# Block compression of a decode step as a two-tap filter with three products for each pair of blocks; sliding-cache copies taken from the input array

### What is the reference?

```python
def compress_blocks(kv, pe, w1, w2):            # for keys and for values
    B, L, KH, D = kv.shape                      # L = 2048 cached rows in 16 pages, KH = 2, D = 64
    c = kv.reshape(B, L // 16, 16, KH, D)       # 128 chunks of 16 rows
    blocks = jnp.concatenate([c[:, :-1], c[:, 1:]], axis=2) + pe[None, None, :, None, :]
    hid = jax.nn.silu(jnp.einsum('bnlkd,ldf->bnkf', blocks, w1))     # 127 blocks, 128 hidden units
    return jnp.einsum('bnkf,fd->bnkd', hid, w2)
...
win = jnp.concatenate([past[1], win_new], axis=1)
return o, rows, win[:, -min(WINDOW, win.shape[1]):]   # the sliding cache is an output too
```

### What was edited?

For each pair of blocks the four products with chunks (two blocks, A and B) become three. With x_e, x_o the even and the odd chunk of a pair and x_e' the even one of the next pair: (A+B) x_o is computed once, A (x_e - x_o) is added to it for the even block, and B (x_e' - x_o) for the odd block. A product now has 128 columns in place of 256, and there are 48 in a sequence in place of 32. VectorE computes A+B once, and for each sequence the two differences; it also adds the products, one operand straight from PSUM, the other a copy of the (A+B) product that ScalarE makes. The first sequence (compressed in the prompt's stretch) keeps the old products. The host packs the chunks of a page as even and odd. The sliding windows are copied from the input array to the output array, after the last sequence's values, when the feed-forward part begins.

```diff
         cab0 = ring[3][:, 0:1024].rearrange("p (k h c) -> p k h c", k=2, h=2)
-        rank = view(ring[3][:, 0:NSLC // 2 * NSLC], NSLC // 2, NSLC)
-        cab = a.take(2, 2, 2 * P)
+        step = view(ring[3], NPAGE, 16, 8)
+        rank = a.take(NSLC // 2, NSLC)
+        msum = a.take(2, P)
         osb = a.take(3, P)
         grt = a.take(36)
-        assert a.lo <= prompt_end
+        wab = [a.take(8, P), view(sbuf[:, TOTAL - 1024:TOTAL], 8, P)]
+        assert a.lo <= prompt_end and prompt_end + SAMPLE_T.size <= TOTAL - 1024
         a.lo = work0
-        chid = a.take(2, 2, P)
+        chid = a.take(2, P, 2)
         kc = a.take(2, P)
         vc = a.take(2, P, rows=NCB)
         vnew = a.take(2, P, rows=DT)
...
                     elif f == "window":
                         sp.wait_ge(so_done, NS)
-                        for b in range(2):
-                            sp.wait_ge(win_stored[b], 16 * (NS // 2))
                     else:
...
                 pages(s, at, page_kv, slice(2 * P, 4 * P), in_pages)
-                if s >= 2:
-                    sp.wait_ge(win_stored[s % 2], 16 * (s // 2))
                 window(s)
...
                 pool.dma_start(mem_out[l], (mkv0, mkv1_tmp)[l]).then_inc(mem_stored, 16)
             tiles_out(pool, "nsa_in", WV)
             pool.dma_start(kv_out, proj[:, CK:WV + 1, :]).then_inc(stored, 16)
+            pool.wait_ge(so_done, NS)
             for s in range(NS):
-                pool.wait_ge(in_pages[s % 2], 16 * (NPAGE + 1) * (s // 2 + 1))
-                pool.dma_start(win_out[s], wcache[s % 2]).then_inc(win_stored[s % 2], 16)
+                pool.dma_start(win_out[s], win_in[s]).then_inc(win_stored, 16)
             for n in (1, 2):
...
             mm = pe.matmul
             w1 = [view(ring[kind], 16, P) for kind in range(2)]
 
-            def compress(s, quarters):
-                if 0 in quarters:
+            def compress(s, kind, products):
+                if (kind, products[0]) == (0, "both"):
                     pe.wait_ge(in_cmp[s % 2], 16 * NPAGE * (s // 2 + 1))
+                    pe.wait_ge(wab_ready, 1)
+                    pe.wait_ge(kvc_ready, s)
+                if (kind, products[0]) == (1, "both"):
                     pe.wait_ge(vnew_ready, s)
-                    pe.wait_ge(kvc_ready, s)
-                if 2 in quarters and s > 1:
-                    pe.wait_ge(seq_done, s - 1)
-                for quarter in quarters:
-                    kind, half = quarter // 2, quarter % 2
+                    if s > 1:
+                        pe.wait_ge(seq_done, s - 1)
+                for product in products:
+                    if product == "even":
+                        pe.wait_ge(diff_ready, 2 * (s - 1) + kind + 1)
+                    to = bank(6 + kind)[:, P * ORDER[product]:P * (ORDER[product] + 1)]
                     for lp in range(8):
-                        last = mm(bank(6 + kind)[:, 2 * P * half:2 * P * (half + 1)], w1[kind][:, 8 * half + lp, :],
-                                  page_cmp[s % 2][:, :, P * kind + 16 * lp:P * kind + 16 * lp + 16],
-                                  start=lp == 0, stop=lp == 7)
-                if 3 in quarters:
-                    last.then_inc(w1_used, 1)
+                        at = 8 * kind + lp
+                        w = dict(both=wab[kind][:, lp, :], even=w1[kind][:, lp, :], odd=w1[kind][:, 8 + lp, :])[product]
+                        x = dict(both=page_cmp[s % 2][:, :, 16 * at + 8:16 * at + 16],
+                                 even=page_cmp[s % 2][:, :, 16 * at:16 * at + 8], odd=step[:, :, at, :])[product]
+                        last = mm(to, w, x, start=lp == 0, stop=lp == 7)
+                if products[-1] == "odd":
+                    last.then_inc((key_done, w1_used)[kind], 1)
 
             def compressed(s):
                 pe.wait_ge(hid_ready, s + 1)
                 for kv in range(NKV):
-                    mm(bank(6)[64 * kv:64 * kv + 64, 0:NCB], C["w2"][:, 0, :], chid[:, 0, kv, 0:NCB],
+                    mm(bank(6)[64 * kv:64 * kv + 64, 0:NCB], C["w2"][:, 0, :], chid[:, 0, 0:NCB, kv],
                        start=True, stop=True)
                 for kv in range(NKV):
-                    last = mm(bank(6)[0:NCB, P + 64 * kv:P + 64 * kv + 64], chid[:, 1, kv, 0:NCB], C["w2"][:, 1, :],
+                    last = mm(bank(6)[0:NCB, P + 64 * kv:P + 64 * kv + 64], chid[:, 1, 0:NCB, kv], C["w2"][:, 1, :],
                               start=True, stop=True)
                 last.then_inc(kvc_done, 1)
...
                 pe.wait_ge(qb_ready, s + 1)
-                pe.wait_ge(cab_ready, s)
+                pe.wait_ge(hsum_ready, 2 * (s + 1))
...
                 if more:
-                    compress(s + 1, (0,))
+                    compress(s + 1, 0, ("both",))
                 importance(s)
                 if more:
-                    compress(s + 1, (1,))
+                    compress(s + 1, 0, ("even", "odd"))
                 turn_window(s)
                 if more:
-                    compress(s + 1, (2,))
+                    compress(s + 1, 1, ("both", "even"))
                 window_values(s)
                 if more:
-                    compress(s + 1, (3,))
+                    compress(s + 1, 1, ("odd",))
                 values(s)
                 if more:
                     compressed(s + 1)
...
+        def hidden_units(act, s):
 
             f = act.activation
             for kind in range(2):
                 act.wait_ge(hsum_ready, 2 * s + kind + 1)
-                last = f(chid[:, kind, :, 0:NCB], sums[:, kind, 0, :].rearrange("p (k c) -> p k c", k=2)[:, :, 0:NCB],
-                         ACT.Silu, bias=pebias[:, kind:kind + 1])
+                h = chid[:, kind, 0:NCB, :]
+                last = f(h, h, ACT.Silu, bias=pebias[:, kind:kind + 1])
             last.then_inc(hid_ready, 1)
...
-        def add_halves(dve, sums):
+        def hidden_first(dve):
 
             for kind in range(2):
-                h = [sums[:, kind, i, :].rearrange("p (k c) -> p k c", k=2) for i in range(2)]
-                dve.tensor_tensor(h[0][:, :, 0:NCB], h[0][:, :, 0:NCB], h[1][:, :, 1:NCB + 1], ALU.add)\
+                first, second = [cab0[:, kind, half, :].rearrange("p (g two j k) -> p g two j k", g=NPAGE, two=2, j=4)
+                                 for half in range(2)]
+                h = chid[:, kind, :, :].rearrange("p (g j two) k -> p g j two k", g=NPAGE, j=4)
+                dve.tensor_tensor(h[:, :, :, 0, :], first[:, :, 0, :, :], second[:, :, 1, :, :], ALU.add)
+                dve.tensor_tensor(h[:, :, 0:3, 1, :], first[:, :, 1, 0:3, :], second[:, :, 0, 1:4, :], ALU.add)
+                dve.tensor_tensor(h[:, 0:NPAGE - 1, 3, 1, :], first[:, 0:NPAGE - 1, 1, 3, :], second[:, 1:NPAGE, 0, 0, :], ALU.add)\
                     .then_inc(hsum_ready, 1)
 
         def act_nsa_sample(act, own):
             f = act.activation
-
-            def halves(s):
-                act.wait_ge(w1_used, s + 1)
-                for kind in range(2):
-                    act.wait_ge(hsum_ready, 2 * s)
-                    for half in range(2):
-                        last = f(cab[:, kind, half, :].rearrange("p (k g c) -> p k g c", k=2, g=NPAGE),
-                                 bank(6 + kind)[:, 2 * P * half:2 * P * (half + 1)]
-                                 .rearrange("p (g k c) -> p k g c", k=2, g=NPAGE), ACT.Copy)
-                last.then_inc(cab_ready, 1)
 
             def output(s):
                 act.wait_ge(so_done, s + 1)
...
                 f(osb[0:ROWS, 2, :], bank(3)[0:ROWS, 2 * P:3 * P], ACT.Copy, scale=gr[0:ROWS, 2:3]).then_inc(osb_ready, 1)
+
+            def both_sum(s, kind):
+                act.wait_ge((key_done, w1_used)[kind], s + kind)
+                f(msum[:, kind, :], bank(6 + kind)[:, 0:P], ACT.Copy).then_inc(msum_ready, 1)
 
             for s in range(NS):
...
                 f(w, w, ACT.Exp, bias=sst[:, 4:5], scale=-1.0, accum_out=sst[:, 13:14]).then_inc(wexp_ready, 1)
+                if s < NS - 1:
+                    both_sum(s + 1, 0)
...
                     .then_inc(sexp_ready, 1)
                 if s < NS - 1:
-                    halves(s + 1)
...
                 dve.tensor_copy(vst[:, 1, :], proj[:, WV, kn]).then_inc(qb_ready, 1)
 
-            def half_sum(s):
-                dve.wait_ge(cab_ready, s)
-                add_halves(dve, cab)
+            def hidden_sums(s, kind):
+                dve.wait_ge(msum_ready, 2 * (s - 1) + kind + 1)
+                h = chid[:, kind, :, :].rearrange("p (c two) k -> p c two k", two=2)
+                for two, product in enumerate(("even", "odd")):
+                    part = bank(6 + kind)[:, P * ORDER[product]:P * (ORDER[product] + 1)]
+                    last = tt(h[:, :, two, :], part.rearrange("p (c k) -> p c k", k=2), view(msum[:, kind, :], P // 2, 2), ALU.add)
+                last.then_inc(hsum_ready, 1)
+
+            def differences(s):
```

(51 more changed lines are left out.)

### Where does the old version spend its time?

One profiled execution on the slowest core, in us unless ns is written; L12 is line 12 of the kernel. 1 busy time (PEld: TensorE's weight loads), 2 busy tenths in 40 slices (PEclk: granted clock), 3 DMA queues, 4 the chain that ended last, 5 costly groups with the idle time before them and its releaser, 6 DMA issues.

```text
span 1948.5 us, 26443 instructions
## 1 busy us (share of the span) xinstructions
PE 1877.6 (96%) x10074; PEld 1507.7 (77%) x10074; DVE 1005.8 (52%) x2291; ACT 519.1 (27%) x1304; POOL 39.4 (2%) x48
## 2 busy tenths in 40 slices
PE   8999898999989999999999999999989999999997
PEld 7778555777768888888887787788867888888886
DVE  5441777343365454455436765565665544445443
ACT  2222876243422221100012523333341221210000
POOL 0000000000000000000010000000001000000001
PEclk9999999999989999999999999999988999999998
DMA  6624000666431222222224112200111222222211
GB/s 251 213 98 144 1 1 2 206 187 196 126 130 65 87 87 87 73 79 87 87 89 174 66 56 80 77 1 1 42 55 59 82 86 87 75 78 86 87 66 46
DMA packets 60798, 175.32 MB, mean 90 GB/s; under 512 B 6529, under 2 KB 39442, under 8 KB 47362
## 3 DMA queue, kind: packets, MB, share of 16 engines
q1 hardware_dynamic: 58050, 162.94, 25.0%
q0 software_dynamic: 2624, 10.70, 1.4%
HBM read 160.68 MB, written 12.93 MB: 89 GB/s over the span
## 4 chain that ended last, share of the span: by engine, by line
PE 88%; ACT 5%; DVE 4%; issue 2%; DMA 0%; POOL 0%; DVEq 0%; SPq 0%; POOLq 0%
PE psum L1864 60%; PE psum L922 5%; PE psum L1414 5%; ACT sbuf L820 2%; PE psum L775 1%; PE psum L1842 1%; PE psum L755 1%; PE psum L1941 1%; PE psum L973 1%; PE psum L657 1%; PE psum L1947 1%; PE psum L1460 1%; PE psum L1535 1%; PE psum L2015 1%; PE psum L1518 1%
## 5 line engine op out<-in xcount | busy, mean ns | idle before, releaser
L1864 PE MATMUL psum<-sbuf 128*128 128x272 f32 x5152 | 1200.2, 394 | 4.5 <-ACT sbuf L2156 1.4
L1864 PEld LDWEIGHTS psum<-sbuf 128*128 128x128 f32 x5152 | 975.0, 190 | 218.2 <-issue 12.4
L2106 ACT ACTIVATE sbuf<-sbuf 128x544 f32<-128x544 f32 x32 | 20.8, 649 | 396.9 <-DVE sbuf L2464 387.5
L1414 PE MATMUL psum<-sbuf 128*128 128x128 f32 (+3 forms) x828 | 110.8, 279 | 16.3 <-DVE sbuf L1690 7.5
L1414 PEld LDWEIGHTS psum<-sbuf 128*128 128x128 f32 (+3 forms) x828 | 98.6, 191 | 25.7 <-DVE sbuf L1690 9.5
L922 PE MATMUL psum<-sbuf 128*128 128x256 f32 x448 | 106.0, 387 | 0.0
L2343 DVE TENSOR_TENSOR sbuf<-sbuf 128x512 f32<-128x512 f32 x92 | 63.4, 689 | 72.0 <-PE psum L1864 71.8
L922 PEld LDWEIGHTS psum<-sbuf 128*128 128x128 f32 x448 | 82.5, 189 | 20.9 <-issue 7.7
L2347 DVE TENSOR_TENSOR sbuf<-sbuf 128x512 f32<-128x512 f32 x92 | 63.8, 693 | 52.2 <-PE psum L1864 50.5
L2192 ACT ACTIVATE sbuf<-psum 128x272 f32<-128x272 f32 x32 | 12.8, 399 | 192.0 <-PE psum L1864 192.0
L1577 ACT ACTIVATE sbuf<-psum 128x384 f32<-128x384 f32 (+2 forms) x76 | 36.2, 478 | 102.3 <-PE psum L1414 86.4
(11 more groups left out here) (408 smaller groups left out, 2044.1 us busy)
## 6 DMA issues: line engine op xcount, KB each, us to landing
sbuf<-in_w SPq DMA_DIRECT2D x100, 1024.0 KB, 4.9
sbuf<-in_pages SPq DMA_DIRECT2D x256, 128.0 KB, 2.7
sbuf<-in_mcache SPq DMA_DIRECT2D x2, 4096.0 KB, 16.1
sbuf<-in_win SPq DMA_DIRECT2D x8, 512.0 KB, 4.5
out_win_o<-sbuf POOLq DMA_DIRECT2D x8, 512.0 KB, 4.9
sbuf<-in_state SPq DMA_DIRECT2D x6, 512.0 KB, 5.6
out_state_s<-sbuf POOLq DMA_DIRECT2D x6, 512.0 KB, 3.0
sbuf<-in_x SPq DMA_DIRECT2D x1, 2176.0 KB, 13.8
```

The costliest lines, as they stand in the source:

```text
L1414: last = mm(bank(pair[x])[0:rows, width * (h - h0):width * (h - h0 + 1)], lhs(h), rhs(h), start=True, stop=True)
L1864: ins = mm(to, lhs(k), rhs(k), start=first and k == 0, stop=k == 3, skip_group_check=True)
```

### What were the times without the change?

| what | value |
|---|---|
| median time | 1947.03 us |
| the profiled execution's own time | 1950.25 us |
| its span in the trace | 1948.5 us |
| TensorE products busy | 1877.6 us (96%) |
| TensorE weight loads busy | 1507.7 us (77%) |
| VectorE busy | 1005.8 us (52%) |
| ScalarE busy | 519.1 us (27%) |
| mean granted TensorE clock | 0.98 |
| share of the chain that ended last: TensorE, ScalarE, VectorE | 88%, 5%, 4% |

### What was predicted before the run?

The prediction took TensorE to bound each sample sequence: 2.7 us less a sequence, 19 us over seven, less 3 us for new waits, gives 16 us saved and 1931 us; range 1917 to 1946 us, eight times in ten.

### Faster or slower?

Run time went down by 1.0%.

The changed kernel took 1926.03 us, the median of five runs (1922.31 to 1929.87), against 1945.45 us for the kernel before, also over five runs: a ratio of 0.990, with a 95% interval of 0.9876 to 0.9924. Its profiled execution took 1928.75 us and has a span of 1927.0 us, 21.5 us less than before.

A forecast was written before the change was run, and what follows sets the result against it.

The forecast's parts named there:

- The pitch of a record: New compression on TensorE: 125 ns from record to record, 96 records in 12.0 us, 2.7 us less a sequence.
- The way to the other side: Compression: each short product pays a whole 187 ns weight load, 18 us a sequence, ending near 1970 us; slower by over 0.5%: 0.10.
- VectorE and ScalarE keep up: Sample stretch: VectorE stays near 15 us of 24 with the differences added; ScalarE's copies become fewer and smaller.
- elements of differences: VectorE, each sequence: about 4,060 elements, 4.8 us, 5 to 6 with short runs, fitting between last product and next scores.
- the shrinking: ScalarE in the chain of waits: four copies, 1.22 us, become two small ones; no saving stated.
- New waits: Sample stretch: importance step, less shelter for softmax and earlier page-load deadlines cost 2 to 3 us in all.
- the first importance step: First sequence: this step waits behind the weight sum and the first differences, about 1 us.

### Why was the prediction right?

**Main cause.** The kernel got faster because TensorE sets the length of each sample sequence, and the compression takes it 11.50 us a sequence in place of 14.73: 96 records at 120 ns instead of 64 at 230. (A float32 product leaves two records in the trace; the pitch is the time from one record to the next in a dense run.) A sequence fell from 26.48 to 23.05 us. With the new products alone and the window stores in their old place a sequence took 23.06 us and the kernel 1923.42 us (ratio 0.9873, 0.9845 to 0.9901); with the window copies moved alone it stayed at 26.48 us and the ratio was 1.0008 (0.9993 to 1.0024). With 32 of the new records added again to each sequence, it grew by 3.57 us, 112 ns a record, and the one run took 1954.77 us: TensorE is the limit after the change too.

**The pitch of a record.** The prediction took 125 ns, between two runs of transposes, so 12.0 us a sequence and 2.7 us saved. Measured were 120 ns, 11.50 us and 3.23 us. The term was right in kind and a little too dear; the transposes at 110 and 150 ns bracketed it. The way to the other side, that each short product pays a whole weight load of 187 ns, did not come about: a load still lasts 189 ns, but one starts every 115 ns. The Trainium skill, on the page "TensorE: Matmul & The Clock Gate", section "LDWEIGHTS (loading the stationary operand)", has a load's time grow with its columns alone, P / 1.2 ns, which gives an estimate of 107 ns for 128. The trace agrees with it to 8 ns as the spacing of loads, not as the duration of the record.

**VectorE and ScalarE keep up.** About 4,060 elements of differences were put at 5 to 6 us and measured 5.00 us, and VectorE is busy 14.86 us of 23.05. ScalarE's four copies, 1.22 us together, became two of 0.28 us each. They and VectorE's sums left the chain of waits; TensorE's first steps for the values and ScalarE's copies of their results took their place there, and the tail behind the compression became 0.25 us shorter (4.62 to 4.37 us). The forecast named the shrinking but put no gain on it.

**New waits.** The prediction took off 2 to 3 us, among it about 1 us for the first importance step, which waits behind the weight sum and the first differences. That wait is there, 0.97 us:

```profile
348.05 2.29 PE L926 MATMUL psum<-sbuf 128*128 128x128 f32 x16
351.32 0.32 PE L983 MATMUL psum<-sbuf 64*64 64x129 f32 x1 [0.97 <-DVE sbuf L1204]
```

(TensorE's timeline in the first sequence; the bracket is the idle time ahead of the importance step.) In the steady sequences read, no wait of the change lies on the chain. Pages do land late for VectorE, 9.9 us of waiting over six sequences, but 2.3 us were left in the sequence read ahead of the importance step. So this deduction was too large in the sample stretch (from VectorE's first queries to the first product after the samples), and six steady sequences gave 6 x 3.43 = 20.6 us. The first gave 5.0 us, more than the others although it holds the new wait, because more of it ran at the lower clock in the kernel before (granted 0.50 from 342 to 348 us, against 1.00 and then 0.53 in the changed kernel): up to its first compression it took 6.98 us and that piece 4.74 us, against 5.15 and 2.29 us in the changed kernel. The last, which has no compression to do, gave back 0.8 us. Together 24.8 us.

**What the sum did not hold.** The profiled execution lost 2.04 us ahead of the stretch and 1.26 us behind it. The first is no effect of the products: the stretch began at 340.60 us in the kernel before and at 342.64 in the changed one, but at 340.84 with the new products alone. With the copies moved it began late in all four traced executions, 342.40 to 343.25 us, though the copies run only after the last sample sequence, past 500 us. What differs ahead of the stretch is the granted clock: from 200 to 300 us, in two halves, it was 0.97 and 1.00 in the two early executions, 0.93 and 0.97 or 0.97 and 0.97 in the four late ones. Whole runs go with the clock in the same way: at a mean of 0.983 the spans were 1943.2 to 1944.0 us before and 1943.2 to 1943.3 with the copies moved alone, at 0.978 they were 1950.4 and 1950.3. So at one clock the copies, with the old products, cost less than 1 us; whether moving them changes the clock is not shown.

The second is not the copies: with them moved alone the rest took 1397.1 us, with the stores in their old place and the new products 1398.3. Nor do the products explain it: it was 1398.3 us with 32 records added to each sequence, but 1396.9 with the products cut to 64 columns. Where that 1.2 us comes from stays open.

The forecast of 16 us saved came out as 19.4 us by the medians. The mechanism was right, and that the total came out so near is in part luck. The sample stretch, which the sum was about, gave 24.8 us in the profiled execution, 8.8 more than forecast: about 7 x 0.5 = 3.5 us from the pitch, 2 us from waits that stayed off the chain, and the rest, on balance, from the shorter tail and the lower clock in the first sequence before, which the sum did not hold. The 3.3 us lost outside the stretch work the other way.

### What carries over to other kernels?

Where TensorE is the limit, an exchange of products for additions is priced by records times pitch. Here a quarter fewer columns in half again as many records cut 22% of the compression's time, because at 128 columns the pitch (120 ns) has just come down to the spacing of the weight loads (115 ns); cut to 64, the columns gained almost nothing. For a lower bound of the pitch ahead of a run, look for a dense run with the same weights and take busy time over count of its loads. The kernel before had loads that products spaced and loads in a dense run, 385 to 500 us:

```profile
L922 PEld LDWEIGHTS psum<-sbuf 128*128 128x128 f32 x281 | 51.3, 187 | 12.2 <-issue 4.1
...
L1014 PEld LDWEIGHTS psum<-sbuf 128*128 128x128 f32 x40 | 4.3, 141 | 0.1
```

The old products (line 922) spaced their loads to 183 ns each; those of the transposes (line 1014) took 108 ns each, against 115 in the changed kernel. That row was enough to see that a short product need not pay a whole load of 187 ns. Then look for work that moved to another engine in the timeline: 5 us more of VectorE cost nothing. Its wait for pages is the margin to watch, 2.3 us in the sequence read; what would bind next was not tried.

### What was not expected of the hardware?

The one run with half the columns in the new products was slower, 1939.15 against 1926.03 us, though a steady sequence was 0.2 us shorter. At 345 us TensorE was at the lower clock (1.2 GHz), as it was with 128 columns. It was busy throughout from there, yet the clock rose only at about 380 us, and with 128 columns at about 349. Records took 7.01 us for 32 in that time and 3.72 us after it. One run shows this; whether the columns made the clock rise so late, or that execution alone, is not shown. With 32 records of 128 columns added to each sequence it rose at about 351 us.
